# A transformer layer on eight cores: order of norm transposes, bias and weight loads, and the early convolution taps

## The diff under test

Six things change. In the attention part the steps nl, nx, t2 and m2P come later in the list, and mostly nx is parted from nl. UP_BANK gives the early halves other banks: uP 2 goes to bank 4 and uP 3 to bank 6, where uP 2 had 6 and uP 3 had 7. The early half 7 was the only one in SPLIT: ScalarE wrote its two outer products to tc and GpSimd added them. SPLIT is now empty, so VectorE does its taps like those of the others, and its tq stands right behind its mi. A wait of ScalarE for that GpSimd work is gone. GpSimd issues the loads of bias tables 2 and 3 before the three wu loads of the same step, where they stood behind them. Seven wd loads used to be issued one at each uO and uC pair from the first on; they are now issued at uC pairs from g = 9 on.

```diff
--- before.py
+++ after.py
@@ -177,17 +177,17 @@
         6: [("qb", 2)], 7: [("qb", 3)], 8: [("cm", 8)], 9: [("qbO", 0)], 10: [("qbO", 1)], 11: [("cm", 9)],
         12: [("qbO", 2)], 13: [("qbO", 3)], 14: [("vaW", 4)], 15: [("vaW", 5)], 16: [("vbW",), ("vx",)],
         17: [("wo", 0, 0), ("yg", 0, 0)], 18: [("ys", 0, 0), ("wo", 0, 1)], 19: [("ys", 0, 1), ("yg", 0, 1)], 21: [("ya", 0), ("vaW", 2), ("cm", 6)],
-        23: [("nl", 10), ("nx", 10)], 24: [("t2", 0), ("cm", 7)], 25: [("wo", 1, 0), ("yg", 1, 0)], 26: [("ys", 1, 0), ("wo", 1, 1)],
-        27: [("ys", 1, 1), ("yg", 1, 1)], 29: [("ya", 1), ("vaW", 3)], 31: [("gt", 11), ("nl", 11), ("nx", 11)], 32: [("t2", 1)],
-        33: [("wo", 2, 0), ("yg", 2, 0)], 34: [("ys", 2, 0), ("wo", 2, 1)], 35: [("ys", 2, 1), ("yg", 2, 1)],
-        38: [("ya", 2), ("wo", 3, 0), ("yg", 3, 0)], 39: [("ys", 3, 0), ("wo", 3, 1)], 40: [("ys", 3, 1), ("yg", 3, 1), ("nl", 12), ("nx", 12)],
-        42: [("t2", 2)], 43: [("ya", 3), ("gt", 10)], 45: [("nl", 13), ("nx", 13)], 46: [("t2", 3)], 47: [("m2P",)],
+        24: [("nl", 10), ("cm", 7)], 25: [("wo", 1, 0), ("yg", 1, 0)], 26: [("nx", 10), ("ys", 1, 0), ("wo", 1, 1)],
+        27: [("ys", 1, 1), ("yg", 1, 1)], 29: [("ya", 1), ("vaW", 3), ("t2", 0)], 31: [("gt", 11), ("nl", 11)], 32: [("nx", 11)],
+        33: [("wo", 2, 0), ("yg", 2, 0)], 34: [("ys", 2, 0), ("wo", 2, 1)], 35: [("ys", 2, 1), ("yg", 2, 1)], 36: [("t2", 1)],
+        38: [("ya", 2), ("wo", 3, 0), ("yg", 3, 0)], 39: [("ys", 3, 0), ("wo", 3, 1)], 40: [("ys", 3, 1), ("yg", 3, 1)], 41: [("nl", 12), ("nx", 12)],
+        43: [("ya", 3), ("t2", 2), ("gt", 10)], 45: [("nl", 13)], 46: [("nx", 13)], 48: [("t2", 3)], 50: [("m2P",)],
         53: [("uP", 0), ("mi", 0), ("tq", 0), ("uP", 1)]})
     s += [("mi", 1), ("tq", 1), ("uP", 2), ("mi", 2), ("tq", 2), ("uP", 3), ("mi", 3), ("tq", 3), ("wh",), ("wo", 4, 0), ("yg", 4, 0), ("ys", 4, 0)]
     s += [("wo", 4, 1), ("ys", 4, 1), ("yg", 4, 1), ("h1",), ("wo", 5, 0), ("yg", 5, 0), ("ys", 5, 0), ("wo", 5, 1), ("ya", 4), ("ys", 5, 1)]
     s += [("yg", 5, 1), ("uP", 4), ("nl", 14), ("nx", 14), ("mi", 4), ("ya", 5), ("uP", 5), ("t2", 4), ("hx",), ("nq", 15), ("nl", 15), ("mi", 5)]
-    s += [("uP", 6), ("nx", 15), ("tq", 4), ("uP", 7), ("h2",), ("t2", 5), ("m2O",), ("mi", 7), ("uP", 8), ("t2", 6), ("mi", 6), ("tq", 5)]
-    s += [("uP", 9), ("mi", 9), ("tq", 9), ("si", 0), ("si", 1), ("si", 2), ("mi", 8), ("tq", 6), ("tq", 7), ("tq", 8), ("si", 3), ("si", 4)]
+    s += [("uP", 6), ("nx", 15), ("tq", 4), ("uP", 7), ("h2",), ("t2", 5), ("m2O",), ("mi", 7), ("tq", 7), ("uP", 8), ("t2", 6), ("mi", 6), ("tq", 5)]
+    s += [("uP", 9), ("mi", 9), ("tq", 9), ("si", 0), ("si", 1), ("si", 2), ("mi", 8), ("tq", 6), ("tq", 8), ("si", 3), ("si", 4)]
     for k in range(2 * NPAIR - 2 * LEAD):
         s += [("uC", 2 * LEAD + k)] + ([("uO", k)] if k < 2 * LEAD else [])
     s += [("dn", d, hf) for d in range(6) for hf in range(2)]
@@ -203,8 +203,8 @@
     return k % 3 if k < 2 * LEAD else (k - 2 * LEAD + 1) % 4
 
 
-UP_BANK = [6, 7, 6, 7, 0, 6, 4, 1, 5, 2]
-SPLIT = (7,)
+UP_BANK = [6, 7, 4, 6, 7, 6, 4, 1, 5, 2]
+SPLIT = ()
 DOWN_PP = [up_pair(40 + d % 4) for d in range(6)]
 
 
@@ -905,7 +905,6 @@
                 act.wait_ge(pool_a, ("O", g - 2))
             if k == "uO" and g < 2:
                 act.wait_ge(dve_attn, "otnH")
-                act.wait_ge(pool_t, 7)
             if k == "uC":
                 act.wait_ge(pool_a, g - 2 if g >= LEAD + 2 else 2)
             if k == "uP":
@@ -1318,16 +1317,16 @@
                     load_hb(1)
                 if n == NUP + 2:
                     pool.wait_ge(pe_pj, LAST_PROJ)
-                if n >= NUP + 2:
-                    for _ in range(min(3, 10 - nwu)):
-                        load_up(nwu)
-                        nwu += 1
                 if n == NUP + 3:
                     pool.wait_ge(pe_cm, ("gt", 11))
                     load_hb(2)
                 if n == NUP + 4:
                     pool.wait_ge(pe_qk, NUP + UNITS_O.index((0, "u3")))
                     load_hb(3)
+                if n >= NUP + 2:
+                    for _ in range(min(3, 10 - nwu)):
+                        load_up(nwu)
+                        nwu += 1
             elif st == ("wo", 5, 1):
                 pool.wait_ge(pe_wo, (5, 1))
                 for g in range(10, NWU):
@@ -1370,7 +1369,7 @@
                 if k != "uP" and g + NWU < NPAIR:
                     pool.wait_ge(pe_up, st)
                     load_up(g + NWU)
-                if k != "uP" and nwd < 11:
+                if k == "uC" and g >= 9 and nwd < 11:
                     load_down(nwd)
                     nwd += 1
```

## The computation

```python
def layer(x):                       # once for the prompt (full attention), once for the sample (windowed)
    h = modulate(rmsnorm(x, g_mix_pre), sh1, sc1)
    qa, ka, va, qb, kb, vb = project(h, w_in)
    oa = attention_a(qa, ka, va)    # sample: 2-D neighbourhood, with a bias table (nabias in the kernel)
    ob = attention_b(qb, kb, vb)    # sample: sliding window with sinks
    x = x + gt1 * rmsnorm(concat(rmsnorm(oa), rmsnorm(ob)) @ w_out, g_mix_post)
    h = modulate(rmsnorm(x, g_ffn_pre), sh2, sc2)
    u = h @ w_up                                        # 1024 -> 5632
    u = left(u) * cw[0] + u * cw[1] + right(u) * cw[2] + cb   # 3 taps over the tokens
    gate, val = split(u)
    return x + gt2 * rmsnorm((silu(gate) * val) @ w_down, g_ffn_post)
```

## Baseline

| | before |
|---|---|
| time, median of 3 runs | 428.94 us (427.78 to 448.99) |
| profiled execution, its own time | 428.87 us |
| profiled execution, span of the slowest core (core 7) | 427.8 us |
| spans of the 8 cores | 419.0 to 427.8 us |
| TensorE (PE) matmul busy | 347.7 us, 81% |
| VectorE (DVE) busy | 211.4 us, 49% |
| ScalarE (ACT) busy | 190.5 us, 45% |
| GpSimd (POOL) busy | 115.9 us, 27% |
| chain that ended last | PE 56%, DMA 21%, ACT 7%, DVE 6%, issue 6%, POOL 3% |

### Its profile

The page is one execution under the profiler, slowest core; times in us unless marked ns, Lnnn a source line. Parts: engine busy times, 40 slices in busy tenths (PEclk is TensorE's granted clock), DMA queues, the critical chain, the costliest instruction groups (busy, mean ns, idle before and its releaser), DMA issues.

```text
span 427.8 us, 7613 instructions; the slowest of 8 cores (419.0 to 427.8 us)
## 1 busy us (share of the span) xinstructions
PE 347.7 (81%) x2698; PEld 188.3 (44%) x2698; DVE 211.4 (49%) x365; ACT 190.5 (45%) x356; POOL 115.9 (27%) x152
## 2 busy tenths in 40 slices
PE   0122698499998987797667999899996999999995
PEld 0121264246554544443323446566563555444442
DVE  1212225632356444515635487988773777323322
ACT  5320025523688654555644367755552555232111
POOL 8200032100357411223100035785432233200000
PEclk9999999879999998989959899999996999999999
DMA  7999999997899987499960069599997000011121
GB/s 170 191 176 160 156 211 253 175 218 274 135 191 182 170 157 136 72 160 164 168 107 0 2 129 197 97 162 160 164 171 156 0 2 0 2 49 49 51 76 73
DMA packets 19685, 55.25 MB, mean 129 GB/s; under 512 B 1824, under 2 KB 8384, under 8 KB 17728
## 3 DMA queue, kind: packets, MB, share of 16 engines
q0 software_dynamic: 13840, 43.11, 60.9%
q1 hardware_dynamic: 5808, 11.65, 8.5%
HBM read 88.94 MB, written 5.78 MB: 221 GB/s over the span
## 4 chain that ended last, share of the span: by engine, by line
PE 56%; DMA 21%; ACT 7%; DVE 6%; issue 6%; POOL 3%; ACTq 0%; DVEq 0%; POOLq 0%
PE pp L543 14%; PE pp L740 12%; DMA wka<-w_a 10%; PE pp L721 9%; DMA wu<-w_up 7%; PE pp L727 6%; PE pp L787 5%; DMA HB<-nabias 4%; PE pp L718 3%; PE pp L535 1%; ACT PT L957 1%; PE pp L704 1%; PE pp L678 1%; PE pp L592 1%; DVE OTnP L1188 1%
## 5 line engine op out<-in xcount | busy, mean ns | idle before, releaser
L721 PE MATMUL pp<-h2T,wu 128*128 128x512 bf16 x272 | 66.2, 388 | 3.3 <-DMA wu<-w_up 3.3
L957 ACT ACTIVATE PT<-pp 128x516 bf16<-128x516 f32 (+5 forms) x52 | 41.6, 811 | 32.1 <-PE pp L662 21.7
L918 ACT ACTIVATE ta<-pp,cst_s 128x772 f32<-128x772 f32 x34 | 33.8, 994 | 46.5 <-PE pp L727 46.5
L727 PE MATMUL pp<-h2T,wu 128*128 128x260 bf16 (+1 forms) x352 | 45.6, 277 | 1.6 <-DVE taO L1084 1.6
L740 PE MATMUL pp<-wd,aTb 128*128 128x512 bf16 x204 | 46.2, 379 | 0.9 <-POOL aTb L1369 0.9
L1369 POOL TENSOR_TENSOR aTb<-ta,ta 128x772 bf16<-128x772 f32 x17 | 31.0, 1822 | 55.3 <-DVE ta L1084 42.4
L1081 DVE SCALAR_TENSOR_TENSOR ta<-pp,cst_s,ta 128x771 f32<-128x771 f32 x34 | 34.7, 1019 | 20.2 <-ACT ta L918 20.2
L727 PEld LDWEIGHTS pp<-h2T,wu 128*128 128x128 bf16 x352 | 34.5, 98 | 14.5 <-issue 2.5
L721 PEld LDWEIGHTS pp<-h2T,wu 128*128 128x128 bf16 x272 | 26.9, 99 | 30.0 <-issue 5.7
L1313 POOL TENSOR_TENSOR sq<-OT 128x256 bf16<-128x256 f32 (+1 forms) x24 | 18.3, 764 | 76.9 <-DVE OT L1173 76.0
L535 PE MATMUL pp<-identb,xn 128*128 128x128 bf16 x96 | 9.3, 255 | 36.4 <-DVE xn L1036 36.4
(11 more groups left out here) (210 smaller groups left out, 594.9 us busy)
## 6 DMA issues: line engine op xcount, KB each, us to landing
wm<-w_mod POOLq DMA_DIRECT2D x12, 1024.0 KB, 21.3
wu<-w_up POOLq DMA_DIRECT2D x22, 512.0 KB, 13.9
wd<-w_down POOLq DMA_DIRECT2D x11, 512.0 KB, 20.6
HB<-nabias POOLq DMA_DIRECT2D x4, 580.5 KB, 15.0
xP<-xp SPq DMA_DIRECT2D x4, 512.0 KB, 11.7
xws<-xw POOLq DMA_DIRECT2D x4, 512.0 KB, 62.0
wo<-w_out POOLq DMA_DIRECT2D x1, 2048.0 KB, 30.8
Gbc<-gsc SPq DMA_DIRECT2D x2, 1024.0 KB, 17.1
```

Of the source, the lines that this page charges most:

```text
L721: pe.e.matmul(ps[b], lhsT=w[:, kc, gv, :], rhs=h2T[:, kc, 0:512], start=(kc == 0), stop=(kc == 7))
L727: ins = pe.e.matmul(dst, lhsT=w[:, kc, gv, :], rhs=h2T[:, kc, lo:NH2], start=(kc == 0), stop=(kc == 7))
L918: act.e.activation(out=t_, in_=pu, func=AF.Identity, bias=cbT[:, ch:ch + 1], scale=cwT[:, ch, 1:2]).then_inc(act_ffn.h, act_ffn.tick(("mid ...
L957: act.e.activation(out=PT[u % 4][:, :, 0:width], in_=src, func=AF.Exp).then_inc(act_attn.h, act_attn.tick(("exp", u)))
```

## A guess before measuring

TensorE was taken to bound the kernel from 150 to 345 us. Gains of 6 + 3.9 + 4 + 5 = 18.9 us, less 4 for returning waits, left 15 us and 414 us, range 408 to 421.

## Measured

New time over old: 0.9545, so faster.

The kernel after the change takes 409.45 us (median of 4 runs, 409.2 to 409.92) against 428.94 us for the kernel before on the same chip (median of the three of its 4 runs that can be compared, 427.78 to 430.37; with the fourth, of 448.99 us, the median is 429.65). The ratio is 0.9545, with a 95% interval of 0.9507 to 0.9582. The forecast was 414 us.

What follows compares the result with a forecast made beforehand.

Steps and rivals of the forecast that it cites:

- About 6 us from the transposes and 3.9 from the table.: Attention: of 8.2 us waiting for xn about 6 come back; the last bias table, loaded ahead of weights, gives 3.9.
- As shortened waits partly come back, I take off 4.: Whole sum: shortened waits partly return at the next producer, so 4 us come off 18.9, leaving 15 us.
- The up-projection of the early halves waits 3.0 us for taps; with the clock about 4.: Early up-projection: bank 4 removes the 3.0 us wait for taps and some slow matmuls behind it, about 4 us together.
- With the down-projection loads put off, 5 us.: Pair loads of wu share the DMA with wd; putting wd off saves a 3.3 us wait and slow matmuls, 5 us.
- The taps of half 7 on VectorE and ScalarE's freedom cancel.: Half 7: VectorE's added taps, 0.76 us twice, and ScalarE no longer waiting for GpSimd (1.6 us taO wait) cancel.
- The way to the other side: Exponentials chain paces attention, later transposes delay h2T, taps delay full blocks: some 5 us stay, 424 us; within 2%, chance 0.10.

## Looking back

### Why the kernel got faster, and where the prediction was right and wrong

**The main cause.** TensorE paced the kernel, and two waits in attention were taken away together: the transposes of the normed rows hardly wait for the norm any more, and the last bias table no longer lands late. The attention stretch fell from 76.9 to 65.1 us, 11.8 of the roughly 18 us by which the cores got shorter at the median (424.3 to 406.5). Neither does much alone. With only the later norms and transposes in the old kernel, attention took 73.9 us and the kernel 0.9948 of its time. With only the early bias loads (the changed kernel with the old attention list, whose attention stretch differs from the old kernel's in that alone) attention took 75.1 us. So the parts are worth 3.0 and 1.8 us singly and 11.8 together.

**Why they hang together.** With the later transposes, TensorE comes to the last table sooner than the table does. The wait for it was 1.4 to 3.9 us on the eight cores of the old kernel. It was 4.9 to 8.0 us with the later norms and transposes alone, 5.6 to 7.0 us in the changed kernel with only the old load order, and none in the changed kernel. On core 1 of the old kernel that load was issued at 202.1 us and the wait for it began at 217.0. In the changed kernel with the old load order the load was issued at 195.5 us, 6.5 us earlier, but TensorE stood there at 207.8, 9.2 us earlier. The load took 17.9 us behind three weight loads, so the wait grew from 2.9 to 5.7 us; ahead of them no bias load on that core took over 11.2 us, and there was no wait. The Trainium skill, "DMA: Bandwidth & Descriptors", section "Two DMAs through the same engine are not ordered", says that within one queue of one DMA engine descriptors start in order but are pipelined. The load that took longer behind three others (17.9 us against at most 11.2) agrees with the first half, and no run here shows the second.

The other way round, with the early table but the old norms and transposes, TensorE no longer waited for the table, but for the attention outputs that VectorE scales it waited 3.4 to 3.7 us, where it had waited 1.8 to 2.1 us in the old kernel and waits 1.5 to 1.6 us in the new one. So there too the next supplier took much of the gain.

**"About 6 us from the transposes and 3.9 from the table."** The forecast had 9.9 us for attention, and core 1 gained 12.2 (77.3 to 65.1). What it missed is the kind of gain. The idle time of TensorE there fell by 6.1 us, from 16.0 to 9.9: the waits on the norm went from 7.5 to 0.7 and on the table from 2.9 to none, while new ones came, 2.6 us on the copy of the values V_W and 0.7 us on ytmp, a product behind the output projection. The other 6.1 us are busy time, 61.3 to 55.2 us for the same matmuls, as the granted clock rose from 0.87 to 0.97. The attention stretch on core 1, first before, then after (start and end, us, busy of TensorE matmuls, its weight loads, VectorE, ScalarE and GpSimd, granted clock, DMA share, GB/s):

```profile
148.40:225.70 77.30, 61.27 (x656) 30.12 (x654) 32.65 (x68) 41.37 (x86) 16.43 (x24) 0.87 0.82 136
147.70:212.80 65.10, 55.21 (x656) 28.21 (x654) 32.22 (x67) 40.89 (x86) 16.41 (x24) 0.97 0.92 152
```

Core 1 is at the upper end: in the mean of the eight cores the stretch lost 11.1 us, of which 4.9 busy and 6.2 idle. I had counted waits alone there. The clock behind the longest wait shows it: with the old load order the 5.7 us of waiting were followed by a clock of 0.50, which is the 1.2 GHz level, until 220 us, where the changed kernel has 1.00. The Trainium skill, "TensorE: Matmul & The Clock Gate", section "HAM oscillation — how this bites in real kernels", tells of the same pattern, a wait for DMA after which the next tile starts at the low clock; this trace agrees.

**"As shortened waits partly come back, I take off 4."** This step failed in size: 15 us were forecast, and 19.5 us were measured (428.94 to 409.45). Waits did come back (2.6 + 0.7 us, and some on the exponentials), but in attention the clock gave more than they took. The sum without that deduction, 18.9 us, comes near the measured gain and equals the 18.9 us between the slowest cores' spans. That is luck, as its terms were off both ways: by the medians of the cores attention gave 11.8 us instead of 9.9, the early halves 1.0 instead of 4, and the full blocks 4.2 instead of 5.

**"The up-projection of the early halves waits 3.0 us for taps; with the clock about 4."** The banks were the cause, but as a price for every core the term was too large: with the old banks alone put back the stretch took 33.2 us instead of 30.5 at the median, thus 2.7 us, with a clock of 1.00. The slow matmuls that I had added come on some cores only. One of the four cores compared in that run had a clock of 0.95 and took 35.0 us, and in the old kernel three of eight had 0.95 and took 32.9 to 33.1 us against 31.3 to 31.5 (core 7, the slowest, among them), with the same waits of 3.0 us as the rest. What decides on which core the clock falls stays open.

**"With the down-projection loads put off, 5 us."** About right: with these loads alone put back the full blocks took 103.7 us instead of 99.2, thus 4.5 us. On core 5 TensorE waited 4.6 us for a weight load that took 31.4 us to land; over six cores this wait was 2.3 to 4.9 us. The delayed loads cost nothing later; the down projection takes 63.5 us in both kernels.

**"The taps of half 7 on VectorE and ScalarE's freedom cancel."** Wrong. Doing all early taps on VectorE costs time. With half 7 alone put back on ScalarE and GpSimd the stretch of the early halves took 28.6 us instead of 30.5, and the kernel 407.85 us, 1.6 less by the medians (the intervals of the totals overlap; the stretches of the eight cores do not). The reason is the bank: the first full block needs it, and TensorE waited 1.7 to 1.9 us on every core for taps that VectorE does behind other work. The later wait for the taps of the sample rows (taO) is 1.0 us in the new kernel and 1.6 us with half 7 put back, so a third of the cost comes back there; that a freer ScalarE is behind this was not tested. The 1.9 us lost here and the 2.7 us won by the banks leave the small gain of the stretch, 31.5 to 30.5 us.

**The way to the other side** had three steps. The 6 us were to come back whole through the chain over the exponentials; they did not, and that wait went from 2.7 us on the slowest core before to 3.6 us on the slowest after. The later transposes were to hold up the modulation of h2T; the first early half, which reads it, waited for nothing. The added taps were to delay the first full block, and they did, by the 1.7 us above.

### What to carry to other kernels

Before pricing a removed wait, follow the engine to its next outside supplier and ask whether that one also comes sooner; a load queued behind others can swallow the gain of a better order, and moving it alone may also show little. On TensorE compare busy times at equal counts of matmuls as well as waits: nearly half of the gain in attention stood in the busy column. When work moves to the engine that reads PSUM last, look at who wants that bank next.

### What the hardware showed that I had not expected

- The clock does not fall behind each gap of one length. Core 1 waited 2.4 us for xn at 163 us in two kernels. In the old kernel the granted clock of the window from 165 to 170 us was 0.56, and with the changed kernel and the old attention list it was 1.00.
- In the old kernel one load of up-projection weights took 30.1 us to land on the slowest core, with down-projection loads between. After the change the longest of the 22 took 19.8 us on the slowest core, at about the same mean rate in the full blocks (107 and 109 GB/s). The loads and their bytes are the same; their order differs.
